# Routed experts in full precision on four column tiles, with a ring of seven weight slots

## The chip, the cores and the metric

The kernel runs on one core of a Trainium2 chip. The core has TensorE (matmuls), VectorE, ScalarE, GpSimd and SyncE, which here only issues transfers; 16 DMA engines move data between HBM and SBUF. The metric is the time of one execution on the device in microseconds (us), the median of several runs.

## What is computed

A two-layer trunk over 256 rows of width 1024: layer 0 is a gated DeltaNet mixer and a dense SwiGLU; layer 1 is sliding-window attention and, at the end, eight experts of which each row goes to two. The work concerned is this last one:

```python
logits = (xt @ router_w).astype(jnp.float32)          # (256, 8)
top_logit, top_idx = lax.top_k(logits, TOP_K)         # TOP_K = 2
gate = jax.nn.softmax(top_logit, axis=-1)
...
    def expert_block(args):
        xblk, e = args
        return (jax.nn.silu(xblk @ w_gate[e]) * (xblk @ w_up[e])) @ w_down[e]
...
out = jnp.zeros((t + 1, d), jnp.float32).at[slot_tok].add(yb * slot_w[:, None])
```

`w_gate` and `w_up` are 1024 x 3584 and `w_down` is 3584 x 1024 for each expert, in fp32: 44 MB an expert, 352 MB in all. The result is added to the residual and normed. With the inputs of the reference the router sends 63, 70, 49, 52, 72, 60, 65 and 81 rows to the eight experts.

## The kernel before

Every engine has its own program, written out by hand; they meet on semaphores. A wait holds all that stands behind it on the same engine. The mixer, the dense SwiGLU and the attention end in `h`, the residual (two tiles of 128 rows). The router's matmuls give logits; VectorE picks the two best, computes each row's position in its expert's list (`pos`), and a one-hot matrix `Pm` gathers the first expert's rows by matmul (`first_gather`, L2064). A short sequence on VectorE (L1488 to L1508) counts the experts with more rows than `BLOCK` = 128 and makes a list of items, each an expert and a block of its rows; `s_items` releases the loops. Here there are eight items, seven in a loop and a last one written apart.

An item runs over seven blocks of 512 of the 3584 hidden columns (`e_pass`, `e_step`, L2160). For each block TensorE computes gate and up (`e_proj`, bank 0 and 1), turns the hidden block of the step before by transposes (`e_turn`), and adds its down product (`e_down`) into banks 3 and 4. All products are split: a value is the sum of a high part, rounded to fp32r, and a low part, and `product` (L1577) runs three matmuls, high x high, high x low, low x high. The 128 rows are the stationary operand, 128 x 128, and the weights are the moving one, 512 columns.

The weights come through three buffers in SBUF (`slot`), one each for gate, up and down, 2 MB a load, issued by SyncE in `e_load` (the issue itself is L410). ScalarE rounds a loaded buffer to its high part in two halves (L762) and VectorE subtracts to get the low part (L1209); then the buffer is free for the next load (`w_lo`). The first loads of the stage (`first_chunk`, a down block, and further blocks as the attention's buffers come free) are issued ahead of the item list. Gate and up blocks are 1024 rows by 512 columns, rows of 2 KB in HBM; down blocks are 512 rows by 1024 columns, rows of 4 KB.

Rows of the following items are gathered by an indirect DMA of GpSimd (L583) and turned by TensorE (`turn_rows`, L2084); the finished item is scaled (`ye`, L1467), and added into `h_rows` in HBM by an indirect DMA (L589). The last item is scattered into `h` by a matmul (`scatter`, L2093) and VectorE adds (L1458), followed by squares (L613), the root on GpSimd, the last norm (L980) and the output. `spare` (L1927) issues matmuls whose result nobody reads.

## Time and profile before

| | |
|---|---|
| time, median of 3 runs | 1498.85 us (1498.6 to 1501.92) |
| profiled execution, span | 1499.8 us |
| TensorE busy | 1464.1 us (98%) |
| VectorE / ScalarE busy | 1130.0 us (75%) / 910.1 us (61%) |
| GpSimd busy | 100.7 us (7%) |
| moved by DMA | 436.96 MB, mean 291 GB/s |

In the tables below PE is TensorE's matmuls and PEld its weight loads, DVE is VectorE, ACT ScalarE, POOL GpSimd and SP SyncE (SPq its queue of transfers). `L1209` is line 1209 of the kernel. Ends of matmuls are modelled, and matmuls overlap in the pipeline: a count over a stretch is worth more than the mean of one. A full-precision fp32 matmul shows as two records. Times are from the start of the span.

### The profile page before, as it was taken

Reading aid. Unit: us, or ns where it says so; the run is one execution under the profiler, and the core shown is the slowest. Engines: PE = TensorE matmul, PEld = TensorE weight load, DVE = VectorE, ACT = ScalarE, POOL = GpSimd, SP = SyncE. Lnnn points to the kernel's source line nnn. Section 1 sums busy time; section 2 is a strip of 40 time slices with the busy share of each in tenths; the row PEclk is TensorE's granted clock in tenths of the full one; section 3 lists DMA queues with packets and bytes.
Section 4 is the critical chain, followed back from the end, with each engine's and each line's share of the span. In section 5 each row is a group of like instructions: output and inputs, shape, how many; then the busy total and the mean of one; then the engine's idle time right before and its main releaser. Section 6 shows DMA issues by size and latency. Waiting matters only on the chain.

```text
span 1499.8 us, 22808 instructions
## 1 busy us (share of the span) xinstructions
PE 1464.1 (98%) x9048; PEld 1228.9 (82%) x9048; DVE 1130.0 (75%) x1073; ACT 910.1 (61%) x875; POOL 100.7 (7%) x68
## 2 busy tenths in 40 slices
PE   6999999999999999999999999999999999999997
PEld 6998859999987578888888888888888888888885
DVE  5765445544454498998888898898988899889786
ACT  5631234443455266776776777777776777777674
POOL 4330010000000000000000000000000000000000
PEclk9999999999999999999999999999999999999999
DMA  7531127555533479999999999999999999999993
GB/s 275 207 116 58 59 67 237 168 185 185 211 128 133 149 272 390 376 374 387 363 367 366 389 390 380 388 374 372 391 376 360 375 388 365 394 377 376 377 387 123
DMA packets 194144, 436.96 MB, mean 291 GB/s; under 512 B 5320, under 2 KB 28160, under 8 KB 193968
## 3 DMA queue, kind: packets, MB, share of 16 engines
q1 hardware_dynamic: 189248, 423.64, 77.0%
q0 software_dynamic: 2832, 9.26, 2.4%
q10 hardware_dynamic: 2016, 3.38, 0.7%
q8 instruction: 36, 0.59, 0.2%
q14 instruction: 12, 0.10, 0.0%
HBM read 428.38 MB, written 7.88 MB: 291 GB/s over the span
## 4 chain that ended last, share of the span: by engine, by line
PE 73%; DMA 10%; DVE 9%; ACT 5%; issue 3%; POOL 1%; DVEq 0%; SPq 0%; ACTq 0%
PE bank L1579 20%; PE bank L1580 20%; PE bank L1581 20%; DVE weights_lo L1209 4%; DMA weights<-in_moe_w_gate 4%; DMA weights<-in_moe_w_up 4%; DMA weights<-in_moe_w_down 2%; PE bank L2005 2%; PE bank L1805 2%; ACT weights_hi L762 2%; DVE ws L1022 2%; PE bank L1615 1%; PE bank L2129 1%; ACT qkv_hi L641 1%; PE bank L1720 1%
## 5 line engine op out<-in xcount | busy, mean ns | idle before, releaser
L1209 DVE TENSOR_TENSOR weights_lo<-weights,weights_hi 128x2048 fp32r<-128x2048 f32 (+1 forms) x396 | 823.0, 2121 | 149.3 <-ACT weights_hi L762 147.8
L762 ACT ACTIVATE weights_hi<-weights 128x2048 fp32r<-128x2048 f32 (+1 forms) x396 | 685.4, 1781 | 274.7 <-DMA weights<-in_moe_w_up 99.7
L1579 PE MATMUL bank<-weights_hi,expert_x_hi 128*128 128x512 f32 x896 | 354.9, 396 | 1.9 <-DVE expert_x_lo L1447 1.0
L1581 PE MATMUL bank<-weights_hi,expert_x_lo 128*128 128x512 f32 x896 | 349.4, 390 | 0.0
L1580 PE MATMUL bank<-weights_lo,expert_x_hi 128*128 128x512 f32 x896 | 349.2, 390 | 0.0
L1579 PE MATMUL bank<-weights_hi,hidden_hi 128*128 128x512 f32 x520 | 204.5, 393 | 3.1 <-DVE hidden_lo L1247 3.1
L1580 PE MATMUL bank<-weights_lo,hidden_hi 128*128 128x512 f32 x520 | 202.6, 390 | 0.0
L1581 PE MATMUL bank<-weights_hi,hidden_lo 128*128 128x512 f32 x520 | 202.6, 390 | 0.0
L1581 PEld LDWEIGHTS bank<-weights_hi,expert_x_lo 128*128 128x128 f32 x896 | 168.3, 188 | 36.4
L1579 PEld LDWEIGHTS bank<-weights_hi,expert_x_hi 128*128 128x128 f32 x896 | 168.3, 188 | 36.3 <-DVE expert_x_lo L1447 1.4
L1580 PEld LDWEIGHTS bank<-weights_lo,expert_x_hi 128*128 128x128 f32 x896 | 168.4, 188 | 33.3
L1579 PEld LDWEIGHTS bank<-weights_hi,hidden_hi 128*128 128x128 f32 x520 | 97.7, 188 | 24.4 <-DVE weights_lo L1209 3.3
L1581 PEld LDWEIGHTS bank<-weights_hi,hidden_lo 128*128 128x128 f32 x520 | 97.6, 188 | 20.7
L1580 PEld LDWEIGHTS bank<-weights_lo,hidden_hi 128*128 128x128 f32 x520 | 97.7, 188 | 19.3
L1579 PE MATMUL bank<-x_hi,weights_hi 128*128 128x256 f32 x320 | 91.0, 284 | 1.2 <-issue 1.2
L1581 PE MATMUL bank<-x_hi,weights_lo 128*128 128x256 f32 x320 | 90.5, 283 | 0.0
L1580 PE MATMUL bank<-x_lo,weights_hi 128*128 128x256 f32 x320 | 90.5, 283 | 0.0
L781 ACT ACTIVATE ws<-bank 128x512 f32<-128x512 f32 x67 | 39.5, 589 | 74.6 <-PE bank L1581 74.5
L1579 PEld LDWEIGHTS bank<-x_hi,weights_hi 128*128 128x128 f32 x320 | 61.4, 192 | 1.8 <-issue 1.4
L1580 PEld LDWEIGHTS bank<-x_lo,weights_hi 128*128 128x128 f32 x320 | 61.4, 192 | 0.4
L589 POOL DMA_INDIRECT h_rows<-ws,slot_row x7 | 23.2, 3311 | 572.6 <-DVE ws L1467 491.6
L1581 PEld LDWEIGHTS bank<-x_hi,weights_lo 128*128 128x128 f32 x320 | 61.4, 192 | 0.0
(338 smaller groups left out, 1593.6 us busy)
## 6 DMA issues: line engine op xcount, KB each, us to landing
weights<-in_moe_w_down SPq DMA_DIRECT2D x56, 2048.0 KB, 9.6
weights<-in_moe_w_up SPq DMA_DIRECT2D x56, 2048.0 KB, 9.5
weights<-in_moe_w_gate SPq DMA_DIRECT2D x55, 2048.0 KB, 9.8
weights<-in_a_w_in SPq DMA_DIRECT2D x7, 2048.0 KB, 8.7
weights<-in_ffn_w_up SPq DMA_DIRECT2D x11, 1024.0 KB, 5.2
weights<-in_ffn_w_gate SPq DMA_DIRECT2D x11, 1024.0 KB, 5.4
weights<-in_ffn_w_down SPq DMA_DIRECT2D x11, 1024.0 KB, 4.9
weights<-in_a_w_out SPq DMA_DIRECT2D x2, 2048.0 KB, 8.0
```

Source lines behind the costliest of these rows:

```text
L589: pool.indirect_dma_start(out=h_rows[:, :], out_offset=bass.IndirectOffsetOnAxis(ap=slot_row[1][:, 0:1], axis=0), in_=ye, in_offset=None, ...
L641: act.activation(qhi[(c + 1) % 2][:, w_], slot[c % 3][:, w_], ACT.Copy).then_inc(q_hi, 1)
L762: act.activation(hi[:, j * n:(j + 1) * n], slot[k][:, j * n:(j + 1) * n], ACT.Copy).then_inc(w_hi[k], 1)
L781: act.activation(act_h, bank[0][:, :], ACT.Silu).then_inc(m.act, 1)
L1022: i_ = dve.scalar_tensor_tensor(out=dst[:, sh:T], in0=src[:, 0:T - sh], scalar=cw[:, w:w + 1], in1=dst[:, sh:T], op0=ALU.mult, op1=ALU.add)
L1209: dve.tensor_tensor(to[:, c], slot[k][:, c], hi[:, c].bitcast(F32), ALU.subtract).then_inc(w_lo[k], 1)
L1579: pe.matmul(dst, ah, bh, start=start, stop=False, skip_group_check=True)
L1580: pe.matmul(dst, ah, bl, start=False, stop=False, skip_group_check=True)
L1581: return pe.matmul(dst, al, bh, start=False, stop=stop, skip_group_check=True)
L1615: m = pe.matmul(b[:, hh * T:hh * T + T], g8[c % 3][:, kt, (2 * t + hh) * P:(2 * t + hh + 1) * P], xt[:, kt, :], start=kt == 0, stop=kt == ...
L1805: m = pe.matmul(bank[banks[q]][:, :], xt[:, kt, t * P:(t + 1) * P], g8[slots[q]][:, kt, :], start=kt == 0, stop=kt == KT - 1)
L2005: m = pe.matmul(bank[2 * t + q][:, :], oT[:, kt, t * P:(t + 1) * P], g8[q][:, kt, :], start=first and kt == kts[0], stop=last and kt == kt ...
```

## The change

Only the expert stage changes. The rows of an item are at most 96, in three lanes of 32 (`BLOCK`). Nothing is split any more: a matmul is a plain fp32 one, with 32 rows of a lane as the stationary operand (128 x 32) on one of four column tiles. The four tiles get the same rows and different columns of the weights, 256 each, and write partitions 0 to 31, 32 to 63, 64 to 95 and 96 to 127 of one bank. In `e_up` a bank holds gate (columns 0 to 255) and up (256 to 511) of one lane, 1024 hidden columns at a time; the 3584 columns are three such blocks and one of 512 (`e_up_last`). The hidden columns are dealt to the tiles in pieces of 32 (`in_lane`), so that VectorE's transpose of 32 x 32 blocks (`e_hidden`) leaves the hidden rows as the down product needs them. `e_turn` and the copies around it go.

The weights go straight from the ring to TensorE: seven slots of 2 MB, filled in the order of use. All loads but the last gate and up block (1024 rows of 2 KB) have rows of 4 KB. Six are issued ahead of the item list; each later one waits for the work on the chunk that was in its slot (`m_gh`, `m_gu`, `m_da`, `m_d`). Gather and scatter are three indirect DMAs each of 128 quarter rows of 1 KB. The list of items allows for up to two further blocks of an expert, with `OVER` five instead of three, in more small VectorE instructions. All `spare` matmuls go. TensorE waits for `m_free`, the end of the scatter before, ahead of the first down step of an item.

```diff
-BLOCK = 128
+LANE = 32
+BLOCK = 3 * LANE
+WIDE = 2 * 512
 OVER = TOPK * T // (BLOCK + 1)
+RING = 7
...
-        first_chunk = nc.alloc_sbuf_tensor_at("first_chunk", [P, KT * ES], F32, offset=ws0 + 4 * 24576)
+        ring = [nc.alloc_sbuf_tensor_at(f"ring{k}", [P, 4 * WIDE], F32, offset=at)
+                for k, at in enumerate((ws0 + 4 * 20480, slot0 + 4 * 2 * KT * 512, slot0, ws0 + 4 * 12288,
+                                        slot0 + 4 * KT * 512, ws0 + 4 * 16384, ws0 + 4 * 24576))]
...
+        def in_ring(i, at):
+
+            k = (at + 4) % RING
+            return k, 48 * i + 16 * (RING_PRE[k] + at // RING + (2 if k in (6, 0, 1, 2) else 1))
...
+            sp.sem_inc(m_d, 1)
+            e_load(6, r4[6], e_in(mg, 0, 0, 0), s_qmm, 4)
+            e_load(0, r4[0], e_in(mu, 0, 0, 0), s_qmm, 4)
+            e_load(1, r4[1], e_in(mg, 0, 0, 1), s_qmm, 4)
+            e_load(2, r4[2], e_in(mu, 0, 0, 1), s_aw, 3)
+            e_load(4, r4[4], e_in(mg, 0, 1, 0), s_aw, 4)
+            e_load(5, r4[5], e_in(mu, 0, 1, 0), s_aw, 4)
...
-            load(1, g8[1], cols(mu[0], ES, ES), w_lo[1], 2 * NF + 2)
...
+            def e_loads(i, e):
+
+                e_load(6, r4[6], e_in(mg, e, 1, 1), m_gh, 3 * i + 1, True)
+                e_load(0, r4[0], e_in(mu, e, 1, 1), m_gh, 3 * i + 1, True)
+                e_load(1, r4[1], e_back(e, 0), m_gu, 12 * i + 3, True)
+                e_load(2, r4[2], e_back(e, 1), m_gu, 12 * i + 3, True)
+                e_load(3, r4[3], e_in(mg, e, 2, 0), m_d, 4 * i + 1, True)
...
+                e_load(2, r8[2], e_in_last(mg, e), m_d, 4 * i + 2, True)
+                e_load(3, r8[3], e_in_last(mu, e), m_gh, 3 * i + 3, True)
...
+                e_load(6, r4[6], e_in(mg, e1, 0, 0), m_gu, 12 * i + 9, True)
+                e_load(0, r4[0], e_in(mu, e1, 0, 0), m_da, 3 * i + 2, True)
...
+            e_load(3, r4[3], e_back(e, 6), m_gu, n_more * 12 + 12, True)
...
+                for b in range(3):
+                    pool.indirect_dma_start(out=xg_e[:, b, :], out_offset=None, in_=xn_quarters[:, :],
+                                            in_offset=bass.IndirectOffsetOnAxis(ap=quarter_row[0][:, b:b + 1], axis=0),
+                                            compute_op=ALU.bypass).then_inc(m_rows, 16)
...
+                for b in range(3):
+                    pool.indirect_dma_start(out=h_quarters[:, :],
+                                            out_offset=bass.IndirectOffsetOnAxis(ap=quarter_row[1][:, b:b + 1], axis=0),
+                                            in_=ye[:, b, :], in_offset=None, compute_op=ALU.add).then_inc(m_added, 16)
+                pool.wait_ge(m_added, i * 48 + 48)
...
+            def e_silu(s, n=256):
+                for b in range(3):
+                    act.wait_ge(m_gu, s * 3 + (b + 1))
+                    act.activation(e_act[:, b, 0:n], bank[b][:, 0:n], ACT.Silu).then_inc(m_act, 1)
...
+            def e_hidden(s, k, n=256, first=False):
+
+                def turned(b):
+                    dve.wait_ge(m_hid, s * 3 + (b + 1))
+                    dve.transpose(hT[k][:, b, 0:n], e_hid[:, b, 0:n]).then_inc(m_hT, 1)
+
+                for b in range(3):
+                    dve.wait_ge(m_act, s * 3 + (b + 1))
+                    if not first:
+                        dve.wait_ge(m_hT, s * 3 + (b - 2))
+                    dve.tensor_tensor(e_hid[:, b, 0:n], e_act[:, b, 0:n], bank[b][:, 256:256 + n],
+                                      ALU.mult).then_inc(m_hid, 1)
+                    if b:
+                        turned(b - 1)
+                turned(2)
...
+            def e_up(i, at, s, first=False):
+                for hf in range(2):
+                    (kg, ng), (ku, nu) = in_ring(i, at + 2 * hf), in_ring(i, at + 2 * hf + 1)
+                    pe.wait_ge(ring_in[kg], ng)
+                    pe.wait_ge(ring_in[ku], nu)
+                    for kt in range(4):
+                        for b in range(3):
+                            if hf == 0 and kt == 0 and not first:
+                                pe.wait_ge(m_hid, s * 3 + (b - 2))
+                            for up in range(2):
+                                for q in range(4):
+                                    m = pe.matmul(by_block(bank[b][LANE * q:LANE * q + LANE, 256 * up:256 * up + 256]),
+                                                  xe[:, 4 * hf + kt, LANE * b:LANE * b + LANE],
+                                                  in_lane(r4[(kg, ku)[up]][:, kt, :], q),
+                                                  start=hf == 0 and kt == 0 and up == 0, stop=hf == 1 and kt == 3,
+                                                  skip_group_check=True)
+                            if hf == 1 and kt == 3:
+                                m.then_inc(m_gu, 1)
+                    if hf == 0:
+                        m.then_inc(m_gh, 1)
...
+            def e_down(i, at, s, h, start=False, stop=False):
+                pe.wait_ge(m_hT, s * 3 + 3)
+                for hf in range(1 if stop else 2):
+                    k, n = in_ring(i, at + hf)
+                    pe.wait_ge(ring_in[k], n)
                     for j in range(4):
...
+                        r = slice((4 * hf + j) * LANE, (4 * hf + j + 1) * LANE)
+                        for b in range(3):
+                            for q in range(4):
+                                m = pe.matmul(bank[3 + b // 2][LANE * q:LANE * q + LANE, (b % 2) * 256:(b % 2) * 256 + 256],
+                                              hT[h][:, b, r], r4[k][:, j, q * 256:(q + 1) * 256],
+                                              start=start and hf == 0 and j == 0 and b != 1, stop=stop and j == 3,
+                                              skip_group_check=True)
+                    m.then_inc(m_d if hf or stop else m_da, 1)
...
+            def item(i, last):
+                s0 = i * 4
+                e_up(i, 0, s0 + 1)
+                pe.wait_ge(m_free, i + 1)
+                e_down(i, 4, s0, 0, start=True)
+                if not last:
+                    slots(i + 1)
+                e_up(i, 6, s0 + 2)
+                e_down(i, 10, s0 + 1, 1)
                 if last:
...
+                    turn_lanes()
+                e_up_last(i, 12, s0 + 3)
                 if not last:
...
+                    turn_rows(i)
+                e_down(i, 14, s0 + 2, 0)
+                if not last:
+                    pe.wait_ge(m_X, i * 2 + 4)
+                    e_up(i, 16, s0 + 4)
+                e_down(i, 20, s0 + 3, 1, stop=True)
```

## Rows read from the trace of the kernel before

**Rows 1.** The page: engines, busy time and share of the span.
```profile
PE 1464.1 (98%) x9048; PEld 1228.9 (82%) x9048; DVE 1130.0 (75%) x1073; ACT 910.1 (61%) x875; POOL 100.7 (7%) x68
```
**Rows 2.** Windows: busy us (x instructions) by engine, granted clock, DMA share, GB/s.
```profile
560.00:845.00 285.00, 283.06 (x1293) 234.00 (x1292) 248.97 (x165) 204.88 (x140) 13.55 (x5) 1.00 1.02 376
845.00:1400.00 555.00, 554.46 (x2532) 458.80 (x2531) 493.86 (x314) 405.65 (x275) 28.20 (x10) 1.00 1.03 379
```
**Rows 3.** Chain of waits from 850 to 1480 us: shares; start us, us, what.
```profile
by line: PE bank L1579 32.3%; PE bank L1581 32.1%; PE bank L1580 32.0%; PE bank L2129 2.6%; PE bank L2090 0.7%; PE bank L2081 0.2%; PE bank L2108 0.0%; issue 0.0%
...
1000.19 0.87 PE bank L2090 x8
...
1357.54 0.87 PE bank L2090 x8
```
**Rows 4.** Timeline of SyncE's issues around the start of the expert stage.
```profile
529.70 0.38 SPq L410 DMA_DIRECT2D weights<-in_moe_w_up  x1
544.84 0.41 SPq L410 DMA_DIRECT2D weights<-in_moe_w_gate  x1
```
**Rows 5.** Windows of 4 us around the end of the transfers.
```profile
1468.00:1472.00 4.00, 4.00 (x21) 3.34 (x20) 2.73 (x2) 4.00 (x3) 0.00 (x0) 1.00 0.80 320
1472.00:1476.00 4.00, 4.00 (x19) 3.28 (x18) 3.03 (x3) 3.62 (x4) 0.00 (x0) 1.00 0.01 4
```
**Rows 6.** Groups by line and form from 520 us: busy us, mean ns, idle before.
```profile
L1209 DVE TENSOR_TENSOR weights_lo<-weights,weights_hi 128x2048 fp32r<-128x2048 f32 x334 | 750.0, 2288 | 109.7 <-ACT weights_hi L762 108.2 <-DVE n_item L1508 1.0
L762 ACT ACTIVATE weights_hi<-weights 128x2048 fp32r<-128x2048 f32 x334 | 623.4, 1917 | 217.4 <-DMA weights<-in_moe_w_up 99.7 <-DMA weights<-in_moe_w_down 69.4 <-DMA weights<-in_moe_w_gate 36.1
```
**Rows 7.** Timeline of TensorE in three stretches: start us, us, partitions*columns, out.
```profile
127.84 5.34 PE L1615 MATMUL bank<-xt,weights 128*128 128x256 f32 x24
...
107.86 2.08 PE L1670 MATMUL bank<-ws 128*64 128x128 f32 x34 [0.43 <-DVE ws L1022]
...
81.83 3.90 PE L1649 MATMUL bank<-cst,ws 128*64 128x1 f32 x128
```
**Rows 8.** DMA packets from 617 to 620 us and from 609 to 612 us.
```profile
DMA packets 580, 1.16 MB, mean 386 GB/s; under 512 B 15, under 2 KB 15, under 8 KB 580
...
DMA packets 314, 1.26 MB, mean 421 GB/s; under 512 B 1, under 2 KB 1, under 8 KB 314
```
**Rows 9.** Windows of 3 us, three with 2 KB packets, then three with 4 KB.
```profile
566.00:569.00 3.00, 3.00 (x17) 2.48 (x15) 3.00 (x2) 2.27 (x3) 0.00 (x0) 1.00 1.06 387
...
598.00:601.00 3.00, 3.00 (x17) 2.49 (x16) 3.00 (x2) 1.61 (x2) 0.00 (x0) 1.00 1.05 386
617.00:620.00 3.00, 3.00 (x17) 2.49 (x16) 2.50 (x2) 3.00 (x4) 0.00 (x0) 1.00 1.05 386
609.00:612.00 3.00, 3.00 (x15) 2.45 (x15) 3.00 (x3) 1.69 (x1) 0.00 (x0) 1.00 1.03 421
...
641.00:644.00 3.00, 3.00 (x18) 2.58 (x17) 3.00 (x4) 2.72 (x3) 0.00 (x0) 1.00 1.01 398
658.00:661.00 3.00, 3.00 (x15) 2.49 (x14) 3.00 (x3) 2.38 (x2) 0.00 (x0) 1.00 1.02 401
```
**Rows 10.** Timeline of VectorE at the item list: first, a run, last.
```profile
530.79 0.15 DVE L1432 TENSOR_TENSOR slot_row<-bank,cst 128x1 uint32<-128x1 f32 x1
...
531.51 1.32 DVE L1492 TENSOR_TENSOR sm<-sm 128x1 f32<-128x1 f32 x7
...
539.00 0.14 DVE L1508 CAST n_item<-sm 1x1 int32<-1x1 f32 x1
```
**Rows 11.** The scatter's indirect DMA: duration on GpSimd, issue to landing.
```profile
L589 POOL DMA_INDIRECT h_rows<-ws,slot_row x7: 2742/3553/3567, 667.0 to 1383.5; - x7
...
DMA to landing us min/median/max: 9.0/10.7/11.9
```
**Rows 12.** Chain of waits at the end of the span.
```profile
1488.30 0.25 PE bank L1581
...
1489.50 0.76 DVE h L1458
```

More of the change, by code:

```diff
@@ L215, in trunk @@
         g8 = [view(s, 0, KT, 512) for s in slot]
-        d4 = [view(s, 0, 4, D) for s in slot]
+        r4 = [view(s, 0, 4, WIDE) for s in ring]
+        r8 = [view(s, 0, KT, 512) for s in ring]
         kq = ws[:, 0:4096].rearrange("p (a j n c) -> p a j n c", a=2, j=JP, n=NC)
@@ L926, in out_half @@
[L926 to L943 removed]
+                act.wait_ge(m_gath, n * 2 + 1)
@@ L1252, in f_hid_rest, with rests @@
                 dve.tensor_tensor(to[:, :], hid, hi[:, :].bitcast(F32), ALU.subtract).then_inc(f_hTl, 1)
-            def rests(m, s, extra=None, more=True, down=True, between=None, last=False):
-                if m is ffn:
-                    f_hid_rest(s - 1)
-                else:
-                    hid_rest(m, s - 1)
+            def rests(m, s, more=True, down=True):
+                f_hid_rest(s - 1)
                 if more:
@@ L1473, in second, with item @@
+            def item(i, last):
+                s0 = i * 4
+                if not last:
+                    one_hot(i + 1)
+                e_hidden(s0 + 1, 1)
+                if not last:
                     advance(i)
                     slots(i + 1)
-                rests(moe, s0 + 1, extra=None if last else lambda: one_hot(i + 1))
-                rests(moe, s0 + 2, extra=None if last else second)
-                with dve.Fori(3, NE - 1) as f:
-                    rests(moe, s0 + f)
-                rests(moe, s0 + (NE - 1), between=None if last else lambda: gathered(i + 1), more=not last,
-                      down=not last, last=last)
+                e_hidden(s0 + 2, 0)
+                e_hidden(s0 + 3, 1, 128)
@@ L2073, in first_gather, with slots @@
                     m.then_inc(m_gath, 1)
-            def slots(n, free=None):
+            def slots(n):
                 pe.wait_ge(m_P, n * 4 + 4)
-                if free is not None:
-                    pe.wait_ge(m_next, free)
-                for t in range(NT):
-                    m = pe.matmul(bank[7][:, 0:2], Pm[:, t, :], slot_rhs[:, t, :], start=t == 0, stop=t == NT - 1)
+                for b in range(3):
+                    for t in range(NT):
+                        m = pe.matmul(bank[5][:, 2 * b:2 * b + 2], Pq[:, t, b, :], slot_rhs[:, t, :],
+                                      start=t == 0, stop=t == NT - 1)
@@ new lines, in turn_rows, with turn_lanes @@
+                for two in range(2):
+                    for b in range(3):
+                        m = pe.transpose(bank[7 - two][:, b * P:(b + 1) * P], xg_e[:, b, two * P:(two + 1) * P], ident)
+                    m.then_inc(m_gath, 1)
+            def turn_lanes():
+                for b in range(3):
+                    for t in range(NT):
+                        m = pe.transpose(bank[7 - b // 2][:, (b % 2) * T + t * P:(b % 2) * T + (t + 1) * P], Pq[:, t, b, :],
+                                         ident)
+                m.then_inc(m_gath, 1)
@@ new lines, in scatter @@
+            def scatter(i):
+                pe.wait_ge(m_X, i * 2 + 3)
+                pe.wait_ge(m_y, i * 3 + 3)
+                for t in range(NT):
+                    for b in range(3):
+                        for q in range(4):
+                            r = slice(LANE * q, LANE * q + LANE)
+                            m = pe.matmul(bank[scatter_at[t][q]][:, 0:256], PT[r, b, t * P:(t + 1) * P], ye[r, b, :],
+                                          start=b == 0, stop=b == 2)
+                            if b == 2:
+                                m.then_inc(m_sc, 1)
@@ L2193, in _ @@
             slots(0)
-            spare(6)
-            e_proj(0, 0, m_g, rows=m_Xl)
-            e_proj(1, 0, m_u)
+            pe.wait_ge(m_X, 2)
+            e_up(0, -5, 0, first=True)
             pe.wait_ge(s_items, 1)
@@ L2199, in _ @@
             with pe.Fori(0, n_more) as i:
-                e_pass(i, False)
-            e_pass(n_more, True)
-            for half_ in range(2):
-                scatter(n_more, half_)
+                item(i, False)
+            item(n_more, True)
+            scatter(n_more)
 def kernel(**inputs):
```

430 lines of the change are left out of this document (158 added, 272 removed).

## The prediction

> **What bounds the kernel now.** I read the page's engine shares first, then the expert stage by windows, then the chain of waits, then the DMA queue. TensorE is busy 98% of the span [rows 1]; that says little, because busy is not at peak, so the question is what ends each wait in the expert stage, which runs from about 530 us to 1488 us and is two thirds of the time. By windows TensorE is busy all of it, VectorE 88%, and the 16 DMA engines are full too, at 376 to 379 GB/s [rows 2]. The chain of waits tells which of the two holds the pace: from 850 us on it is TensorE's matmuls and nothing else, and the turning of the next expert's rows (L2090) comes round every 119.1 us (1000.19, 1357.54: three periods in 357.35) [rows 3]. An expert is 7 x (8+8+8) = 168 products of three passes, 504 matmuls of 512 columns. But DMA is no looser. 163 chunks of 2.097 MB are issued from 544.84 us [rows 4] until the transfers end at about 1471.3 us (a window of 4 us from 1468 is 80% busy, the next is empty) [rows 5]: 926.5/163 = 5.68 us a chunk, 119.4 us an expert of 21 chunks. Two resources of equal length stand side by side; whoever wants time must shorten both. VectorE and ScalarE spend 750 and 623 us on splitting weights into high and low parts [rows 6], just under the limit.
>
> **The change, part by part.** (1) Splitting goes: 334 VectorE and 334 ScalarE instructions in the stage [rows 6]. Both were under the bound, so that alone gives nothing; the chain has no such step after 850 us. It does remove the lag from a landed chunk to its use.
>
> (2) TensorE. Three lanes of 32 rows, four column tiles. An up step (1024 columns of gate and of up) is 8 x 3 x 2 = 48 groups of four matmuls of 256 columns; an expert has 3.5 such steps = 168 groups. Down is 28 blocks x 3 lanes = 84 groups. A full-precision matmul shows as two records: 24 records of 256 columns take 5.34 us [rows 7], (5.34 - 0.38)/23 = 0.216 us each, so 0.431 us a matmul. If the four tiles of a group run side by side an expert is 252 x 0.431 = 108.7 us. The trace of before has no group of four; it has pairs. 34 records of 128 columns on two column tiles take 2.08 us [rows 7], 0.11 us a pair, and one record of 128 columns alone would be half of 0.216: two tiles at the price of one. Issue is no obstacle: 128 records of one column follow each other in 3.90 us [rows 7], 0.030 us a record with its weight load, against 8 records in 0.431 us here (0.054). The bounds are four side by side (108.7 us) and two (217 us); I take four, since the pair shows no loss at all and nothing in it is shared that four would exhaust, but the moving reads of four streams are not shown. The slot lists (12 records) and six transposes (eight take 0.87 us [rows 3]) and the edges between shapes are some 3 us, my estimate: 112 us an expert.
>
> The Trainium skill ("TensorE: Matmul & The Clock Gate", Part 3, measured speedup vs the span model) gives only 2.38x for three column tiles. This trace's pairs show 2x for two, so they disagree in a steady stream. By that rule four tiles would be 108.7/0.79 = 137 us; it is rival C.
>
> (3) DMA. The bytes stay: 8 experts x 44 MB. (With blocks of 96 rows an expert over 96 would be loaded twice; the fullest has 81, so there are 8 passes as before.) Shape and queue change. Before, 14 of 21 chunks have rows of 2 KB; after, 19 of 21 have 4 KB. In 3 us windows in which nearly all packets are of one kind (580 packets for 1.16 MB, 314 for 1.26 MB [rows 8]), 2 KB run at 387, 386, 386 and 4 KB at 421, 398, 401 GB/s [rows 9], means of 386 and 407. A chunk then takes 5.43 or 5.16 us: an expert 14 x 5.43 + 7 x 5.16 = 112.1 before, 2 x 5.43 + 19 x 5.16 = 108.9 after, 3% less. Scaled to the real 5.68 us (which has the gathers, scatters and dips in it) that is 5.52 us a chunk, 115.9 us an expert. Gather and scatter go from 128 packets of 4 KB to 384 of 1 KB for three quarters of the bytes; taken as equal. Seven slots instead of three buffers (before, a slot is free only once it has been split) can only help against dips; bounds for a chunk are 5.68 (no gain) and what TensorE can take (112/21 = 5.33).
>
> The same skill ("DMA: Bandwidth & Descriptors", where 436 GB/s comes from) holds that HBM limits such loads to about 358 GB/s. The windows show 379 as a mean, so the trace goes beyond it; if there were a ceiling of that kind just above, it would be rival A.
>
> (4) The queue's order. SyncE issues in order; each load waits for the consumer of the chunk seven back. The first new chunk after the preload waits for the item count, behind it all the rest. On VectorE the count takes 530.79 to 539.00 us, some 40 instructions of 0.2 us (seven in 1.32 us) [rows 10]; now it is 77, 16 us, so about 545 us after a gather that is ready about 2 us sooner. Nothing waits for it but the queues: TensorE has the first up step (21 us, from 529). Six chunks are loaded by then instead of five (the fifth issued at 529.70 us [rows 4]): 162 remain, from 545 us.
>
> (5) The item's edge. TensorE now waits before the first down step for the previous scatter. One indirect DMA takes 3.55 us to issue and 10.7 us to land [rows 11], and there are three: 1 + 2 x 3.5 + 3.5 + 10.7 = 22 us (some of it overlapping), behind an up step of 21 us (23 at DMA's pace). Between 0 and 3 us for 7 items, and TensorE has 4 us of slack: I take nothing. GpSimd has the gather behind it, which is wanted much later.
>
> (6) Silu, product and transpose: 12 rounds an expert, under 20 us of VectorE even at 1 us a transpose. The filler matmuls go; if TensorE's clock falls there, the first up step gets longer behind the wait for the count.
>
> (7) The end. Before, 11.3 us from the last expert matmul (1488.55) to the span's end [rows 12]. After: copies of the results (an estimated 1), the scatter's first matmuls (1.5), eight VectorE adds of 256 columns at some 0.5 (one of 512 takes 0.76 [rows 12]), 4, and the same 7.5 us as now from there: 14 us. The last chunk lands one down step (12 groups, 5.2 us) before.
>
> Sum: 545 + 162 x 5.52 + 5 + 14 = 1458 us of span, against 1499.8. The median of the runs shown is 1 us under the profiled span, so **1457 us**.
>
> **The rivals.** A: transfers get no faster (HBM and not packets set 379 GB/s; for: the share is full in both kinds of window; against: the windows' rates). 545 + 162 x 5.68 + 19 = 1484 us. B: DMA gets faster than TensorE (no split traffic in SBUF, deeper queue; windows reach 421). Then TensorE bounds: 529 + 8 x 112 + 14 = 1439 us. C, the slower one: four tiles do not run side by side, in the stream of moving reads. The place is every group of up and down. It decides from (1499.8 - 14 - 529)/8 = 119.6 us an expert, that is if the groups take over 0.464 us instead of 0.431, 8% more. With pairs only it is 529 + 8 x 220 + 14 = 2300 us; at 0.54 us a group, 529 + 8 x 139.5 + 14 = 1659 us (the skill's ratio is of this size). For it: no group of four in the trace. Against: no loss in pairs. D: the edge in (5) is longer than the slack, say by 5 us: 7 x 5 = 35 us, 1492 us.
>
> **How the numbers follow.** Forecast 0.58 (1445 to 1470), A 0.12, B 0.13, D 0.04, C 0.13. Measurement can tell about 0.3% (4.5 us). Faster: all but C and a part of D, 0.84; same 0.03; slower 0.13. The range takes in forecast, A, B and most of D, 1432 to 1492; C lies far off and is the part left out.
>
> **What would show it.** Groups: 24 matmuls of an up block in 0.431 us each four, 20.7 us a step; if a step takes over 22.3 us with its data landed, C holds. DMA: period of the turned rows near 116 us, TensorE waiting for ring loads near 4 us an expert; a period of 119.4 with those waits is A, one of 112 with SyncE waiting for TensorE is B. Rate near 390 GB/s. A wait of TensorE for the scatter's landing before each item's first down step would show D. Wrong altogether if VectorE's transposes or the count come out on the chain.

## The result, and the profile after

The changed kernel takes 1538.99 us (median of 4 runs, 1532.95 to 1544.66) against 1499.32 us for the kernel before: ratio 1.026, interval 1.024 to 1.029. It is slower by 2.6%, where 2.8% faster was forecast and the range ended at 1492. The profiled execution has a span of 1531.1 us.

The page of the kernel after answers to [rows 1] and names the queues; engines first (busy us, share, instructions), then packets by queue.

```profile
PE 1426.8 (93%) x22533; PEld 1078.7 (70%) x22533; DVE 380.8 (25%) x849; ACT 260.6 (17%) x524; POOL 114.8 (7%) x96
...
q8 instruction: 185, 3.03, 0.8%
```

VectorE and ScalarE have emptied as the diff says (1130 and 910 us before). TensorE has 22533 matmul records instead of 9048, and its busy share is down from 98% to 93%. The windows of the expert stage answer to [rows 2]:

```profile
560.00:845.00 285.00, 261.75 (x4955) 182.95 (x4951) 25.01 (x80) 12.38 (x33) 18.49 (x15) 0.97 0.97 376
845.00:1400.00 555.00, 506.45 (x9920) 357.54 (x9916) 48.66 (x153) 24.92 (x67) 30.82 (x24) 0.98 0.94 357
```

TensorE was full and is idle for 48.6 of the 555 us; DMA was full too (1.03, 379 GB/s) and is down to 0.94 and 357 GB/s. Nothing is at its limit. What TensorE waits for (engine, line, releaser: us in total, times, longest), from 560 to 1500 us:

```profile
PE bank L2134 <- issue: 40.8, 12, 5.3
PE bank L2154 <- issue: 27.4, 14, 2.5
```

"Issue" is time in which it waits for nothing that the profile shows: no load, no semaphore. The transposes of the next expert's rows (L2095, six in each of seven items; start of the first and the last) give the period, (1392.5 - 631.9)/6 = 126.8 us an item against 119.1 in [rows 3] and 115.9 in the forecast:

```profile
L2095 PE MATMUL bank<-cst,xn x42: 272/273/330, 631.9 to 1392.5; 128*128 128x128 f32 x42
```

The chain of waits shows where in an item it goes (start us, us, what). One item, from the narrow last gate/up block (L2154, 128 columns) over down (L2169) and gate/up (L2134) to the jump of TensorE's loop and past it:

```profile
871.44 3.80 PE bank L2154 x134
875.24 1.63 issue
876.87 3.70 PE bank L2154 x128
880.57 2.52 issue
883.09 3.48 PE bank L2154 x119
...
887.37 10.50 PE bank L2169 x192
897.87 20.72 PE bank L2134 x384
918.59 5.18 PE bank L2169 x96
923.77 5.22 issue
929.00 3.63 PE bank L2134 x29
932.62 1.59 issue
934.21 19.40 PE bank L2134 x354
```

Two places. At the jump back to the top of the loop, 5.2 us of nothing, then 29 records in 3.63 us where they take 1.57 at the usual 0.054, then 1.6 us of nothing: the granted clock is at its lower level there, 0.50, that is 1.2 GHz, after those 5 us in which TensorE stood still. A window of 4 us at the same place of an earlier item:

```profile
676.00:680.00 4.00, 3.63 (x29) 1.39 (x30) 0.00 (x0) 0.00 (x0) 2.22 (x2) 0.50 1.06 367
```

And in the narrow block two gaps with 128 records between them, 256 instructions with their weight loads. Where nothing is missing the groups run as forecast: 384 records in 20.72 us, 8 records (one group of four tiles) in 0.432.

What is missing, the experiments below show, are the instructions themselves. The trace has a DMA queue of its own for them, in packets of 16 KB: a packet for each 256 instructions of TensorE. From 560 to 1440 us, the kernel before (packets, MB, share):

```profile
q8 instruction: 5, 0.08, 0.0%
```

and the kernel after:

```profile
q8 instruction: 138, 2.26, 1.0%
```

An item has 2208 records of the experts' matmuls and as many weight loads, 4416 instructions, and 18 records of slot lists and turned rows: 17.4 packets' worth. The trace has 19.9 packets an item (132 in the 840 us from 560 to 1400). The kernel before carries out some 1090 instructions an item, and its loop drew next to no packets. The single packets lie at the gaps. At one jump TensorE's matmuls stop at 671.28; a packet that started at 670.90 doesn't bring them back, another one starts at 673.26, and they go on at 676.19. The next packet starts at 679.10, and TensorE, which has stopped once more at 679.82, goes on at 681.51.

### The profile page after: what moved, and what is told of

The parts are those of the page before. It is cut to its first block, busy times and chain, and to the rows that moved or that the text cites. A ratio compares the mean times of both kernels' runs of the same rounds, so it can differ in the third digit from the quotient of the medians.

```text
span 1531.1 us, 48589 instructions
## 1 busy us (share of the span) xinstructions
PE 1426.8 (93%) x22533; PEld 1078.7 (70%) x22533; DVE 380.8 (25%) x849; ACT 260.6 (17%) x524; POOL 114.8 (7%) x96
## 4 chain that ended last, share of the span: by engine, by line
PE 84%; issue 5%; DVE 5%; ACT 3%; DMA 1%; POOL 1%; SPq 0%; POOLq 0%; DVEq 0%; ACTq 0%
PE bank L2134 32%; PE bank L2169 19%; PE bank L2154 6%; PE bank L1595 5%; PE bank L1596 5%; PE bank L1597 5%; PE bank L2015 2%; PE bank L1821 2%; DVE ws L1038 2%; PE bank L1631 1%; ACT qkv_hi L669 1%; DMA ring<-in_moe_w_up 1%; PE bank L2086 1%; PE bank L1736 1%; PE bank L1719 1%
## 5 line engine op out<-in xcount | busy, mean ns | idle before, releaser
L2134 PE MATMUL bank<-ring,xt 128*32 128x256 f32 x9216 | 522.9, 384 | 43.0 <-issue 40.8
L2134 PEld LDWEIGHTS bank<-ring,xt 128*32 128x32 f32 x9216 | 337.0, 111 | 222.3 <-issue 69.1
L2169 PE MATMUL bank<-ring,ws 128*32 128x256 f32 x5376 | 302.2, 379 | 1.4 <-issue 1.4
L2169 PEld LDWEIGHTS bank<-ring,ws 128*32 128x32 f32 x5376 | 199.3, 110 | 95.4 <-issue 1.9
L2154 PE MATMUL bank<-ring,xt 128*32 128x128 f32 x3072 | 92.6, 276 | 27.4 <-issue 27.4
L2154 PEld LDWEIGHTS bank<-ring,xt 128*32 128x32 f32 x3072 | 87.4, 111 | 31.6 <-issue 31.3
L1225 DVE TENSOR_TENSOR weights_lo<-weights,weights_hi 128x1024 fp32r<-128x1024 f32 x62 | 73.1, 1221 | 39.6 <-ACT weights_hi L790 39.6
L790 ACT ACTIVATE weights_hi<-weights 128x1024 fp32r<-128x1024 f32 x62 | 62.0, 1050 | 57.3 <-PE bank L1597 57.3
L1595 PE MATMUL bank<-qkv_x_hi,qkv_hi 128*128 128x256 f32 x192 | 55.9, 291 | 0.0
L1597 PE MATMUL bank<-qkv_x_hi,qkv_lo 128*128 128x256 f32 x192 | 55.2, 288 | 0.0
L1596 PE MATMUL bank<-qkv_x_lo,qkv_hi 128*128 128x256 f32 x192 | 55.0, 287 | 0.0
```

The lines of the kernel that those rows point to most:

```text
L790: act.activation(hi[:, j * n:(j + 1) * n], slot[k][:, j * n:(j + 1) * n], ACT.Copy).then_inc(w_hi[k], 1)
L1225: dve.tensor_tensor(to[:, c], slot[k][:, c], hi[:, c].bitcast(F32), ALU.subtract).then_inc(w_lo[k], 1)
L1595: pe.matmul(dst, ah, bh, start=start, stop=False, skip_group_check=True)
L1596: pe.matmul(dst, ah, bl, start=False, stop=False, skip_group_check=True)
L1597: return pe.matmul(dst, al, bh, start=False, stop=stop, skip_group_check=True)
L2134: m = pe.matmul(by_block(bank[b][LANE * q:LANE * q + LANE, 256 * up:256 * up + 256]), xe[:, 4 * hf + kt, LANE * b:LANE * b + LANE], in_lan ...
```

## The experiments

The theory after these readings: the loop's instructions no longer stay with the engine, and every item pays for them twice, at the jump (about 9 us) and in the narrow block, which uses up instructions twice as fast (about 4 us). The rivals: the loop's jump and registers in themselves, the weights' stream, which holds TensorE in a way the profile doesn't name, and the loads' order.

**a1_straight.** TensorE's first six items written out, so that six jumps are gone.

```
-            with pe.Fori(0, n_more) as i:
+            for i in range(E - 2):
+                item(i, False)
+            with pe.Fori(E - 2, n_more) as i:
                 item(i, False)
```

> TensorE's first six items are written out one after the other, and only the last turn of the loop is a loop: the same matmuls, waits and loads, six backward jumps fewer, seven times the code. Theory (the instruction stream): the idle stretches of TensorE come from its code, some 4400 instructions of 64 bytes an item, which is read again from HBM in packets of 16 KB over the DMA engines that carry the weights; a backward jump throws away what was read ahead. Then the 5.1 us idle and the 2.4 us after it go with the jump, and the stretch at half clock behind them too (29 records in 3.63 us instead of 1.6), 8 to 10 us an item; the idle inside the last up block (1.6 and 2.8 us) stays, since it comes from the rate of use. Period 116 to 118 us instead of 126.3, time 1470 to 1480 us. Rival 1 (the weights are late and the trace does not show the wait): no change, 1535 us. Rival 2 (longer code is read even later): slower, over 1545 us.

1481.98 us (4 runs), ratio to the kernel before 0.988 (0.987 to 0.990): 57 us less than the changed kernel, and 1.2% under the kernel before. The period, (1340.0 - 633.3)/6 = 117.8 us, is as expected; the time lies 2 us above the expected 1470 to 1480. Its timeline (start us, us, what) has no gap between the down product and the next gate product, and both gaps of the narrow block:

```profile
743.49 3.70 PE L2154 MATMUL bank<-ring,xt 128*32 128x128 f32 x128 [2.21 <-issue]
749.69 1.30 PE L2154 MATMUL bank<-ring,xt 128*32 128x128 f32 x40 [2.50 <-issue]
750.92 0.88 PE L2095 MATMUL bank<-cst,xn 128*128 128x128 f32 x6
751.73 10.57 PE L2169 MATMUL bank<-ring,ws 128*32 128x256 f32 x192
762.11 20.90 PE L2134 MATMUL bank<-ring,xt 128*32 128x256 f32 x384
782.83 5.36 PE L2169 MATMUL bank<-ring,ws 128*32 128x256 f32 x96
788.01 2.34 PE L2134 MATMUL bank<-ring,xt 128*32 128x256 f32 x40
```

**a2_quarter and a3_straight_quarter.** The changed kernel and a1_straight with a quarter of the weights' rows loaded in six of the seven slots, the matmuls as they were.

```
+            full_load = e_load
+            def e_load(k, dst, src, free, count, turn=False):
+                if k == 3:
+                    full_load(k, dst, src, free, count, turn)
+                else:
+                    full_load(k, dst[:, 0:1, :], src[:, 0:1, :], free, count, turn)
```

> The changed kernel with its loop, but each load behind the item list, save those of one slot, brings a quarter of its rows only (the rest of a slot keeps old weights; the result is not the reference's). DMA carries some 0.3 of its bytes, TensorE does all its work. Theory (instruction stream, held up by the weights' traffic): the gaps shrink, the period goes from 126.3 to 113 to 118 us, the span to 1425 to 1465 us. Rival 1 (weights late): 112 us an item, all gaps gone, 1420 us. Rival 2 (the jump costs 5 us by itself, whatever DMA does): the 5.1 us at the jump stay, those of the last up block go, 119 us.

> Both edits together: no jump back and a third of the DMA traffic (not the reference's result). Theory: TensorE's own time is left, 110 to 113 us an item, 1410 to 1425 us. If it stays over 116 us, TensorE's matmuls themselves are slower than 8 records in 0.431 us, and neither code nor weights are the cause.

a2_quarter: 1501.71 us (one run), (1361.2 - 625.7)/6 = 122.6 us an item at 136 GB/s. The theory's 113 to 118 us was wrong, and rival 2, with 119, is nearer: the narrow block has no gaps, but the jump keeps most of its price with a third of the traffic (3.8 to 4.2 us of nothing, and 1.7 to 2.8 behind the 29 records), and the slow clock with it:

```profile
780.15 5.36 PE L2177 MATMUL bank<-ring,ws 128*32 128x256 f32 x96
789.67 3.57 PE L2142 MATMUL bank<-ring,xt 128*32 128x256 f32 x29 [4.16 <-issue]
796.02 10.31 PE L2142 MATMUL bank<-ring,xt 128*32 128x256 f32 x156 [2.77 <-issue]
```

a3_straight_quarter: 1445.71 us (one run), (1304.1 - 627.1)/6 = 112.8 us an item, as expected (the expected time of 1410 to 1425 us was added up too small: eight such items, the 529 us ahead of them and the end make 1444), TensorE full from 560 to 1400 us, and the narrow block without a gap:

```profile
728.87 10.82 PE L2162 MATMUL bank<-ring,xt 128*32 128x128 f32 x383
```

So the narrow block's gaps, unlike the jump's, need the weights' traffic. In that block three packets start 3.4 to 3.5 us apart (from 732.1 us on), fast enough for 256 instructions in 3.5 us. TensorE's own time is 112.8 us an item, where the forecast had 112.

**a4_half_work and b1_half_2k.** Half of the experts' matmuls left out, all loads kept, to see what the stream does when nothing holds it; b1_half_2k also reads gate and up in the loop in pieces of 2 KB, as the kernel before does.

```
-                    for kt in range(4):
+                    for kt in (0, 3):
...
-                for kt in range(KT):
+                for kt in (0, 3, 4, KT - 1):
...
-                    for j in range(4):
+                    for j in (0, 3):
```

```
-                e_load(6, r4[6], e_in(mg, e, 1, 1), m_gh, 3 * i + 1, True)
+                e_load(6, r8[6], e_in2(mg, e, 1, 1), m_gh, 3 * i + 1, True)
...
```

> The changed kernel with half of the expert matmuls left out (two of four row blocks of each chunk; not the reference's result), all loads in full. TensorE needs some 57 us an item, so the loads set the pace: it measures what DMA can do with rows of 4 KB and seven slots. Prediction's term: 5.52 us a chunk, a period of 115.9 us, span 1455 us. Rival (no faster than before): 5.68 us, 119.4 us, 1484 us. The code is half as long, 141 KB an item.

> The changed kernel with half of the experts' matmuls left out (rows 1 and 2 of each group of four are not multiplied, so the output isn't the reference's), as in a4_half_work, and inside the loop over the items the gate and up chunks of the first three column blocks are read in pieces of 2 KB again (1024 rows of 512 columns) instead of 4 KB (512 rows of 1024 columns). Bytes and their number of chunks stay. Theory (larger pieces are what made the stream faster, as the prediction said): the period of an item goes from the 113.0 us of a4_half_work to 116 to 119 us, 1465 to 1490 us in all. Rival (the piece size does nothing, the stream was only limited by waits for TensorE and VectorE before): 113 us an item, 1440 to 1446 us.

1442.09 and 1467.22 us (one run each). The window from 560 to 1400 us of a4_half_work:

```profile
560.00:1400.00 840.00, 536.97 (x8340) 312.39 (x8340) 81.04 (x252) 42.55 (x113) 54.95 (x43) 0.81 1.03 401
```

and of b1_half_2k:

```profile
560.00:1400.00 840.00, 523.07 (x8050) 303.27 (x8054) 78.77 (x246) 40.52 (x108) 54.94 (x43) 0.79 1.04 389
```

(1300.3 - 622.2)/6 = 113.0 us an item with 4 KB pieces, (1322.9 - 625.0)/6 = 116.3 with 2 KB: 2.8% for the piece size. b1_half_2k came out as its theory said. a4_half_work is faster than both of its expectations: the loads would have allowed more than the forecast gave them (5.38 us a chunk against 5.52), so they aren't what makes the changed kernel slow.

**b2_small_code and c3_smaller_code.** The loop kept, a quarter of the rows loaded, and matmuls left out until the loop's code is small.

```
-                    for kt in range(4):
+                    for kt in (0, 3):
...
-                for kt in range(KT):
+                for kt in (0, KT - 1):
...
-                    for j in range(4):
+                    for j in (0,):
```

```
-                                for q in range(4):
+                                for q in (0, 2):
```

> The changed kernel with its loop over the items, but with so much of the experts' matmuls left out that the loop's instructions are under 128 KB (about 112 KB an item where the changed kernel has 283 KB), and with a quarter of the weights' rows loaded, as in a2_quarter; the output isn't the reference's. Theory (what is lost at the jump is the supply of instructions that the loop's code is too large to keep): in the loop next to no 16-KB instruction packets on queue 8 instead of about 18 an item, no gap over 0.5 us on TensorE between the last down product of an item and the first gate product of the next, and none in the next 5 us, where a2_quarter had 4 and 2 to 3 us. Rival (the jump itself, its register work or the restart of the engine's queue costs it, whatever the size of the code): a gap of 4 to 5 us stays in each item.

> b2_small_code with the gate and up products of the wide blocks made for two of the four column tiles alone: some 324 matmuls an item where b2_small_code has 516, so that a pass of the loop has about 5 packets' worth of instructions (82 to 90 KB) where b2_small_code drew 8 packets a pass (131 KB). The output isn't the reference's. Theory (a loop whose instructions stay in the engine's memory costs no packets and nothing at its jump, as the kernel before shows with some 67 KB of them; the limit lies between 67 and 131 KB): at most one packet an item and no gap at the jump over 0.5 us. Rival (every jump back over more than a packet or two throws the instructions away, and the kernel before is free of it for another reason): 5 to 6 packets an item and a gap of 3 us at the jump.

973.77 and 977.92 us (one run each; most of the experts' work is gone). The counts of matmuls in the second of these expectations took four gate/up blocks for three; it is 420 and 276 an item, 1680 and 1104 instructions, that is 108 and 71 KB at 64 bytes (16 KB for 256). Over six items, 583 to 898 us, the instruction queue drew 54 packets in b2_small_code and 2 in c3_smaller_code:

```profile
q8 instruction: 54, 0.88, 1.2%
```

```profile
q8 instruction: 2, 0.03, 0.0%
```

What TensorE waited for in the same stretch, b2_small_code and then c3_smaller_code:

```profile
PE bank L2142 <- issue: 21.7, 7, 3.4
```

```profile
PE bank L2177 <- POOLq L629: 25.9, 6, 4.6
...
PE bank L2177 <- issue: 0.5, 1, 0.5
```

The theory's limit was wrong for b2_small_code: 108 KB are still fetched anew, nine packets a pass (the second expectation has eight), with 3.1 us of nothing at the jump. With 71 KB they are not, and the gap at the jump is gone (the 4.3 us a pass that are left wait for GpSimd, a wait that the items of full length don't show). The jump itself costs nothing; a jump over more code than is kept does. The limit lies between 71 and 108 KB of matmul instructions. The 67 KB that the second expectation gives the kernel before are what it carries out in a pass; three of the seven blocks there are one inner loop, so its code is about 50 KB.

The packets also tell what a jump throws away. Written-out code draws what its instructions fill (17.5 packets an item in a1_straight, 16.0 in c1_wide_straight below), the same items in a loop about two more (19.9 in the changed kernel, 17.9 in c2_wide_loop below), and b2_small_code draws nine for 6.7 packets' worth. At a jump, then, part of a packet and about one that was read ahead are lost. That the 29 records after the jump, 58 instructions, are the same in every pass of the changed kernel, a2_quarter and c2_wide_loop suggests that the loop begins near the end of a packet, which would be the reason for the second gap; no run moved it.

The Trainium skill has this in "Runtime: NRT & Kernel Launch" (Instruction fetch mechanics): TensorE's instruction memory is a FIFO of 128 KiB refilled in blocks of 16 KiB, and a taken branch to a target outside the current window of two pages stalls. The packets of 256 instructions and the stall at the jump agree with it. Neither size fits both loops as it stands: with two pages the 71 KB loop should stall, and it doesn't; 128 KiB should hold the 108 KB one, and it is fetched anew. An estimate with the page's 128 KiB, eight blocks: 108 KB that begin inside a block can touch eight, and one read ahead makes nine, as many as b2_small_code drew; no run tests this. The page also calls the straight-line cost "mostly hidden"; the narrow block of a1_straight, at 256 instructions in 3.5 us under full weights' traffic, shows 2.2 to 2.5 us of it in the open.

**b4_before_straight.** The control: the kernel before with its loops written out in the same way.

```
-            with pe.Fori(0, n_more) as i:
+            for i in range(E - 2):
+                e_pass(i, False)
+            with pe.Fori(E - 2, n_more) as i:
                 e_pass(i, False)
...
-                with pe.Fori(3, NE - 1) as f:
+                for f in range(3, NE - 1):
```

> The kernel before, with TensorE's first six items written out one after the other and its inner loop over the column blocks written out too; nothing else is changed and the whole computation is done. It is the control for a1_straight. Theory (the kernel before lost nothing to its loops, since their instructions stayed in the engine's memory, and at its slow rate of instructions the 16-KB packets arrive well ahead of need): some 25 to 40 more instruction packets between 560 and 1440 us than the 5 it had, no new gap on TensorE, 119 us an item and 1496 to 1502 us. Rival (written-out code is faster in itself, so a1_straight's gain says nothing of the changed kernel): 1480 to 1492 us. Rival (any fetch of instructions under the weights' traffic costs a gap): 25 packets of 1 to 2.5 us each, 1520 to 1560 us.

1501.72 us (one run), the same as before. From 560 to 1440 us it has 32 packets instead of 5, one for 28 us:

```profile
q8 instruction: 32, 0.52, 0.2%
```

Written-out code isn't faster in itself, and a packet every 28 us hides. What decides is how fast the instructions are used up.

**b3_mixed_straight.** An attempt to slow that down: the narrow block's 192 matmuls spread among 96 of down (the edit's core).

```
+                e_down_half(i, 10, s - 2, 1, 1, before=lambda j: up_last_kt(kg, ku, j, s))
+                pe.wait_ge(m_hT, (s - 1) * 3 + 3)
+                e_down_half(i, 14, s - 1, 0, 0, before=lambda j: up_last_kt(kg, ku, 4 + j, s))
```

> a1_straight (TensorE's first six items written out one after the other), and in each item the matmuls of the last gate/up block, half as wide as the others (128 columns), are no longer 192 in a row: each of its eight kt groups of 24 stands before one group of 12 down matmuls (256 columns), over the second half of one down step and the first half of the next. The whole computation is done. Theory (the gaps of 2.5 us in that block, 5 us an item, come from instructions that are used up twice as fast there as they arrive under the weights' traffic): at 1.33 times the usual rate instead of twice, the gaps fall to under 1.5 us an item; an item takes 114 to 116 us instead of 118.3, near what the loads allow (113), and the kernel 1450 to 1466 us, most likely 1458. Rival 1 (the supply is short over the whole item and the wait comes back elsewhere): 117 to 118 us an item, 1475 to 1484 us. Rival 2 (the last block's results are now needed 2.6 us after its end instead of 5.2 us, and TensorE waits for ScalarE and VectorE there): 1 to 2 us an item back, 1465 to 1475 us.

1489.49 us (5 runs), ratio to before 0.993 (0.992 to 0.995), slower than a1_straight. The expectation was wrong. An item takes (1345.7 - 640.8)/6 = 117.5 us; the gaps are smaller and more of them:

```profile
750.07 0.40 PE L2150 MATMUL bank<-ring,xt 128*32 128x128 f32 x7
751.69 1.39 PE L2150 MATMUL bank<-ring,xt 128*32 128x128 f32 x41 [1.23 <-issue]
```

Four packets start 5.9 to 6.2 us apart (the first at 736.7 us), with a gap of 0.9 to 1.2 us behind each of the last three; 256 instructions last only 4.8 to 5.0 us between the gaps. So under the full stream there are 6 us from one packet to the next; mixing spreads the lack over twice as many instructions instead of ending it. What it loses against a1_straight stands at the ends, where the mixed block needs its chunks earlier: a load issued at 594.91 us takes 19.6 us to land, and TensorE stands at that slot's semaphore for 4.3 us (to 614.6); before the last block it stands 3.1 us, again until a load has landed. The profile puts both down to "issue", so that word alone doesn't prove a lack of instructions.

**c1_wide_straight.** Fewer instructions instead. Half of gate's and half of up's rows of the last block go side by side into one slot (two DMAs of 1 MB), and one matmul takes both as 256 columns.

```
-                        for up in range(2):
-                            for q in range(4):
-                                m = pe.matmul(by_block(bank[b][LANE * q:LANE * q + LANE, 256 * up:256 * up + 128]),
-                                              xe[:, kt, LANE * b:LANE * b + LANE], in_lane(r8[(kg, ku)[up]][:, kt, :], q),
+                            for q in range(4):
+                                m = pe.matmul(two_blocks(bank[b][LANE * q:LANE * q + LANE, 0:512]),
+                                              xe[:, 4 * hf + kt, LANE * b:LANE * b + LANE],
+                                              r4[k][:, kt, :].rearrange("p (u j q l) -> p u j q l", u=2, q=4, l=LANE)[:, :, :, q],
```

> a1_straight, and the last gate/up block (128 columns a tile) is loaded otherwise: each of its two ring slots gets half of the rows of gate and the same half of the rows of up side by side, by two DMAs of 1 MB (in pieces of 2 KB, as before), so that one matmul takes gate's 128 and up's 128 columns together. The block's 192 matmuls of 128 columns become 96 of 256 columns; TensorE's columns, the bytes and the results stay, the whole computation is done. Theory (a 16-KB packet of instructions takes 6.2 us to come when TensorE asks for it under the full weights' traffic, as the packets of b3_mixed_straight at 742.83, 749.05 and 754.92 show; 256 instructions last 3.5 us in the narrow block, 5.2 us in the mixed one and 6.9 us elsewhere, so that alone the wide form leaves no gap): an item takes 113.5 to 115.5 us instead of 118.3, the kernel 1444 to 1462 us, most likely 1452. Rival (the loads are what holds it, and the gaps were filled by them anyway): 117 to 118.5 us an item, 1473 to 1484 us. Rival (the gaps move to other blocks, since the packets come late whatever the block): gaps of 2 us or more stay in the item, 1470 to 1482 us.

**1455.23 us** (5 runs), ratio to the kernel before 0.971 (0.970 to 0.972): the best of all, 2.9% under the kernel before, with (1309.0 - 627.6)/6 = 113.6 us an item. Its window from 560 to 1400 us:

```profile
560.00:1400.00 840.00, 827.97 (x14974) 566.09 (x14970) 78.78 (x246) 40.42 (x108) 54.88 (x43) 1.00 1.02 399
```

and all that TensorE's matmuls waited for in it:

```profile
PE bank L2140 <- DMA ring<-in_moe_w_up: 10.9, 8, 3.3
```

TensorE and DMA are both full again, the latter at 399 GB/s; no "issue" is left, and period and time are as expected.

**c2_wide_loop.** The same with the loop back, to price the jump alone: the two lines of a1_straight's edit undone.

> c1_wide_straight with TensorE's loop over the items kept, as the changed kernel has it: the changed kernel but for the form of its last gate/up block. It prices the jump alone. Theory (the jump costs 5 us without instructions, 2.5 us for the second packet and 2 us at half clock, some 8 to 9 us an item, less what the loads would take back): 121 to 123 us an item, 1496 to 1514 us. Rival (once the rest of the item has no gaps, the packets run ahead far enough for the jump to cost 3 us or less): 1465 to 1480 us.

1507.5 us (one run), (1367.2 - 627.8)/6 = 123.2 us an item. The chain of waits at one jump:

```profile
781.65 5.18 PE bank L2178 x96
786.83 5.28 issue
792.11 3.63 PE bank L2140 x29
795.73 1.69 issue
```

Period and time are as its theory said. The four kernels make a square. Taking the jumps out brings 57 us with the narrow block and 52 with the wide one; widening brings 31 us with the loop and 27 without; both bring 84. By the periods a jump is 123.2 - 113.6 = 9.6 us of an item (126.8 - 117.8 = 9.0 with the narrow block), and six of seven passes end in one: 54 to 58. The narrow block is 117.8 - 113.6 = 4.2 us (3.6 with the loop), seven times: 25 to 29.

## Why the prediction was wrong

The step that failed is one sentence of (2): "Issue is no obstacle: 128 records of one column follow each other in 3.90 us". The row is right, and it was read for more than it holds. Those 128 records are 256 instructions with their weight loads, exactly one packet's worth: a burst that short says how fast TensorE takes instructions that it has, and nothing of how fast more of them come. The forecast counted columns and bytes and never instructions: 2226 matmul records an item against 544. Two things then followed that no term stood for, so that the forecast had them at nothing: the jump over 4416 instructions of 64 bytes, 283 KB a pass, where the kernel before has about 50 KB of code in its loop, and the narrow block, which uses up a packet in 3.5 us. The page of before had the row to ask the question with, queue 8 with 36 packets in the whole span, though not the answer, since its loop drew only 5 of them in the expert stage.

By the steps:

- (1), (6): right. VectorE and ScalarE are off the chain after the item list, at 381 and 261 us.
- (2), the matmuls: right. 8 records in 0.432 us against 0.431; 112.8 us an item (a3_straight_quarter) against 112. The row's 0.030 us a record was compared with 0.054 alone; the narrow block needs 0.027, and with its instructions at hand TensorE does that too (a3_straight_quarter). Rival C fell, four column tiles run side by side at no loss, and with it the 2.38x of the Trainium skill's "TensorE: Matmul & The Clock Gate" (Measured speedup vs the span model), which a steady stream of four doesn't show. The point from which C decides, 119.6 us an item, was passed, by another mechanism.
- (3), the stream: the mechanism right, the size too small. Pieces of 4 KB give 2.8% (forecast 3), but a chunk takes 5.38 us instead of 5.52 (a4_half_work). Scaling to the 5.68 of before carried over something that went with the change: with before's mix of pieces b1_half_2k takes 116.3/21 = 5.54. Whether that was the loads' waits for the splitting engines or something else, no run separates. Rival A fell. The 358 GB/s that the Trainium skill's "DMA: Bandwidth & Descriptors" (Where 436 GB/s comes from) gives as HBM's limit doesn't hold for this core, at a mean of 401 over 840 us.
- (4): close. The first load behind the count is issued at 547.9 us instead of 545; TensorE waits 1.1 us for a load once, at 561 us.
- (5), rival D: right to take nothing. No wait of TensorE for the scatter shows in the kernel after.
- (6), the clock: the forecast put a fall at the first step. There the granted clock is 1.00 (532 to 560 us); it is 0.51 just before, from 520 to 526, where the kernel before has 0.73. The fall that the runs price is the one at each jump, after 5 us of standstill, 2 us each time.
- (7): right, 12.8 us from the last expert matmul to the end (1518.3 to 1531.1) against 14.

What the sum lacked is then six jumps and seven narrow blocks: 84 us by the difference of the changed kernel and c1_wide_straight (1538.99 - 1455.23), 79 to 87 by the periods. The median lies 82 us above the forecast. c1_wide_straight, which has everything of the change but these two, takes 1455.2 us. That it agrees with the forecast of 1457 is partly luck. The forecast let the loads set the pace, and had them 162 x (5.52 - 5.38) = 23 us too slow; in fact TensorE alone has a span of 1443.9 us (a3_straight_quarter) and the loads alone 1440.2 (a4_half_work), two limits too close to call one of them the bound, and together they have 1453.6, with 10.9 us of TensorE waiting for loads.

What stays open: why the limit for a loop lies under 108 KB, what sets the 6 us from one packet to the next under the weights' traffic, and why so little is read ahead of TensorE that it stops after 134 records of the narrow block in the changed kernel (after 216 in the item of a1_straight shown). No run took these apart.

## What to carry to other kernels

When a change multiplies the number of instructions (narrower tiles, smaller matmuls, unrolled bodies), count them for each pass of a loop and for each microsecond, and look up the instruction queue in the profile. A loop body of 71 KB of matmul instructions was free here and one of 108 KB was not. At 283 KB straight code beat the loop, and the form with more columns an instruction beat the one with fewer. Idle time of an engine that is put down to "issue", with all its data landed and a packet of the instruction queue starting in it, is the sign to look for.

## What the runs showed of the hardware

- Instructions come in packets of 16 KB for 256 of them on a DMA queue of their own, and compete with data: in a block that used up 256 in 3.5 us, they kept pace at 148 GB/s (3.4 to 3.5 us apart, a3_straight_quarter) and came 5.9 to 6.2 us apart at 386 to 388 GB/s (b3_mixed_straight, a1_straight), at a cost of up to 2.5 us a packet. Whether it is the weights' bytes or the number of their packets that delays them, no run tells.
- A jump back over 283 KB of code costs 4.9 to 5.4 us, then 1.4 to 2.0 us more after 29 records, which run at the clock's lower level (0.50) for 3.63 us; at 136 GB/s it is 3.8 to 4.2 and 1.7 to 2.8 us. Over 108 KB the jump costs 3.1 us (b2_small_code), over 71 KB nothing (c3_smaller_code).
- A jump back draws about two packets more than the code fills (19.9 an item against 17.5, 17.9 against 16.0).
- Four column tiles of 32 rows in full fp32 run side by side without loss: 384 records of 256 columns in 20.72 us, 0.432 us a group of four matmuls, where one matmul of 256 columns takes 0.431 [rows 7].
- The 16 DMA engines sustained 401 GB/s over 840 us with pieces of mostly 4 KB (a4_half_work), and 389 with mostly 2 KB (b1_half_2k).
